# First attention of a two-block transformer step: GpSimd multiplies the softmax weights of each head by the reciprocals of their sums, VectorE computes the reciprocals

## The diff under test

`head_normed` on DVE keeps the reciprocals, which now release a new semaphore `a_r`. The two multiplications go to GpSimd's program, between its early DMAs and `post(0, ...)`; the second of them releases `a_n`, for which PE's `head_turn` waits as before. The wait of DVE for its own reciprocals is gone.

```diff
+        a_r = sem("a_r")
...
             gp.dma_start(gain_b[:], a["norm_mix_post"][0].partition_broadcast(P)).then_inc(gain_in, 16)
+            for g in range(H1):
+                m = st1[:, g % 2, :]
+                pool.wait_ge(a_r, g + 1)
+                for i, c in ((0, slice(0, P)), (1, slice(P, 384))):
+                    x = pb1[:, g % 2, c]
+                    ins = gp.tensor_scalar(x, x, m[:, 4 + i:5 + i], None, ALU.mult)
+                ins.then_inc(a_n, 1)
             for i in range(TT):
                 post(0, i)
...
                 m = st1[:, g % 2, :]
                 v.wait_ge(a_e, g + 1)
-                chain(ve.reciprocal(m[:, 4:6], m[:, 2:4]))
-                for i, c in ((0, slice(0, P)), (1, slice(P, 384))):
-                    x = pb1[:, g % 2, c]
-                    ins = ve.tensor_scalar(x, x, m[:, 4 + i:5 + i], None, ALU.mult)
-                ins.then_inc(a_n, 1)
+                ve.reciprocal(m[:, 4:6], m[:, 2:4]).then_inc(a_r, 1)
```

## The computation

```python
s_own = jnp.einsum('bhqd,bhkd->bhqk', q_blk, k_own).astype(f32) - slopes[:, None, None] * dist_own
s_own = jnp.where(dist_own >= 0, s_own, -jnp.inf)
...
p = jax.nn.softmax(scores, axis=-1).astype(v_blk.dtype)
...
o = o.transpose(1, 0, 3, 2, 4).reshape(bsz, seq, H * dh)
return o @ w_o
```

## Baseline

| | us |
|---|---|
| median of 3 runs | 991.74 (991.13 to 991.87) |
| the profiled execution | 992.34 |
| its span, first to last instruction | 990.2 |
| PE busy | 973.7 (98%) |
| DVE busy | 729.6 (74%) |
| ACT busy | 533.6 (54%) |
| POOL busy | 119.6 (12%) |
| PE's share of the chain that ended last | 83% |
| granted TensorE clock | 1.00 |

### Profiler output for the unedited kernel

The page is one execution under the profiler, slowest core; times in us unless marked ns, Lnnn a source line. Parts: engine busy times, 40 slices in busy tenths (PEclk is TensorE's granted clock), DMA queues, the critical chain, the costliest instruction groups (busy, mean ns, idle before and its releaser), DMA issues.

```text
span 990.2 us, 14879 instructions
## 1 busy us (share of the span) xinstructions
PE 973.7 (98%) x5465; PEld 799.6 (81%) x5465; DVE 729.6 (74%) x1086; ACT 533.6 (54%) x774; POOL 119.6 (12%) x142
## 2 busy tenths in 40 slices
PE   9999999999999999999999999999999999999998
PEld 6888888888887888888788888878877788888886
DVE  5788777786678879878788686989768876545454
ACT  6546474454456676874534343466287654434341
POOL 1000100000001001761200000014913110000000
PEclk9999999999999999999999999999999999999999
DMA  9992589799746978016899889648240338656551
GB/s 343 384 354 71 190 302 366 272 360 375 255 139 209 394 267 338 2 43 198 242 367 374 319 297 337 231 155 286 86 171 2 129 86 282 198 178 190 191 165 48
DMA packets 113795, 227.66 MB, mean 230 GB/s; under 512 B 5040, under 2 KB 58560, under 8 KB 113744
## 3 DMA queue, kind: packets, MB, share of 16 engines
q1 hardware_dynamic: 112192, 222.34, 63.1%
q0 software_dynamic: 1408, 4.54, 2.0%
q10 hardware_dynamic: 144, 0.10, 0.1%
HBM read 225.90 MB, written 1.06 MB: 229 GB/s over the span
## 4 chain that ended last, share of the span: by engine, by line
PE 83%; DVE 6%; DMA 3%; issue 3%; ACT 2%; POOL 1%; SPq 1%; DVEq 0%; ACTq 0%; POOLq 0%
PE psum L2044 79%; DMA arena<-in_k_dist 1%; DMA raw<-in_ffn_w_in 1%; PE psum L2729 1%; PE psum L2584 1%; DVE arena L1417 1%; DMA raw<-in_attn_w_qkv 1%; PE psum L2447 1%; PE psum L2063 1%; PE psum L2658 1%; DVE arena L1468 1%; DVE wlo L1349 0%; DVE adaw L1370 0%; DVE arena L1394 0%; POOL adaw L686 0%
## 5 line engine op out<-in xcount | busy, mean ns | idle before, releaser
L1349 DVE TENSOR_TENSOR wlo<-raw,whi 128x2048 fp32r<-128x2048 f32 (+1 forms) x155 | 307.9, 2002 | 137.3 <-ACT whi L806 137.0
L2044 PE MATMUL psum<-whi,xhi 128*128 128x512 f32 x888 | 350.2, 396 | 1.9 <-ACT xhi L861 1.0
L2044 PE MATMUL psum<-wlo,xhi 128*128 128x512 f32 x888 | 343.3, 390 | 0.0
L806 ACT CAST whi<-raw 128x2048 fp32r<-128x2048 f32 (+1 forms) x156 | 261.0, 1682 | 149.6 <-PE psum L2044 101.5
L2044 PE MATMUL psum<-whi,xlo 128*128 128x512 f32 x888 | 337.0, 390 | 0.0
L2044 PEld LDWEIGHTS psum<-whi,xhi 128*128 128x128 f32 x888 | 166.9, 188 | 37.4 <-issue 2.1
L2044 PEld LDWEIGHTS psum<-whi,xlo 128*128 128x128 f32 x888 | 166.7, 188 | 35.6
L2044 PEld LDWEIGHTS psum<-wlo,xhi 128*128 128x128 f32 x888 | 167.0, 188 | 33.1
L1370 DVE SCALAR_TENSOR_TENSOR adaw<-adaw,crow 128x1024 f32<-128x1024 f32 x112 | 131.9, 1221 | 3.5 <-DMA adaw<-in_ada_w 3.3
L2044 PE MATMUL psum<-whi,hhi 128*128 128x512 f32 x296 | 115.5, 390 | 0.1
L2044 PE MATMUL psum<-whi,hlo 128*128 128x512 f32 x296 | 115.3, 389 | 0.0
(11 more groups left out here) (287 smaller groups left out, 989.0 us busy)
## 6 DMA issues: line engine op xcount, KB each, us to landing
adaw<-in_ada_w SPq DMA_DIRECT2D x48, 1024.0 KB, 6.9
raw<-in_ffn_w_in SPq DMA_DIRECT2D x88, 512.0 KB
raw<-in_ffn_w_out SPq DMA_DIRECT2D x44, 512.0 KB
raw<-in_w_up SPq DMA_DIRECT2D x16, 1024.0 KB
raw<-in_w_down SPq DMA_DIRECT2D x16, 1024.0 KB
raw<-in_hgrn_w_in SPq DMA_DIRECT2D x16, 1024.0 KB
raw<-in_attn_w_qkv SPq DMA_DIRECT2D x10, 1024.0 KB
adaw<-in_kv_ada_w SPq DMA_DIRECT2D x8, 1024.0 KB, 8.7
```

The lines of the kernel that those rows point to most:

```text
L806: sc.copy(whi[:, s, 0:width], raw[:, s, 0:width]).then_inc(hi_ready[s], 1)
L1349: ve.tensor_tensor(wlo[:, s, 0:width], raw[:, s, 0:width], whi[:, s, 0:width].bitcast(F32), ALU.subtract).then_inc(lo_ready[s], 1)
L2044: return te.matmul(dst, lhsT, rhs, start=start, stop=stop, skip_group_check=open_)
```

## Forecast, written ahead of the run

PE, busy 98%, bounds the kernel, with a ring over three engines in the heads. Losses of 0.06 us at head 1 and 0.32 at head 5 make 0.38: 991.74 + 0.38 = 992.1 us, range 990.9 to 993.7.

## Timing with the edit

The edit hardly moved the run time (+0.15%).

The changed kernel took 993.32 us (median of 22 runs) beside 992.05 us for the kernel before (22 runs, one of them an outlier of 5098 us). The ratio of the two is 1.0015 with a 95% interval of 1.0009 to 1.0021: about 1.5 us slower (the medians alone are 1.27 us apart), which lies within the 0.2% that count as no change. The forecast had 0.38 us. Of the 1.2 us between its 992.1 and the 993.32, 0.3 belongs to the kernel before, whose median was 991.74 when the forecast was made. Its range holds the time and its direction is right, but the loss is nearly four times as large as forecast. That factor is what the rest of this text explains.

A forecast was written before the change was run, and what follows sets the result against it.

The forecast's parts named there:

- pair p: Time of GpSimd's two multiplications per head, 128x128 and 128x256: taken as 0.93 us, with ends 0.40 and 1.22.
- the sum: Loss at heads 1 and 5 together: 2p - 1.48, or 0.38 us at p = 0.93; 3p - 2.92 if p exceeds 1.45.
- What bounds the kernel: Whole kernel: PE is busy 98% of the span, so only time in which PE waits can be won.
- a ring over engines: In the heads: row minima, exponentials, `head_high` and low part over three engines set each turn, 2.31 us.
- What the removal gives: Heads on DVE: some 4.0 us less work, worth nothing inside the ring; wait for ACT grows from 0.17 to about 0.65.
- The prediction's own sign of being wrong: A pair over 1.45 us, turns shorter than 2.31, or a difference that arises behind 98 us.
- the lower price: GpSimd's pair near line rate: 384 columns in 0.32 us plus dispatch, putting the sum at or below zero.
- The first place, head 1,: Transposes of head 1 start at 80.37 + p; the ring starts p - 0.87 = 0.06 us later.
- The room of the turns behind it,: Turns behind head 1: the way over PE takes 3.18 + p of 4.63 us; nothing more lost up to p = 1.45.
- GpSimd too slow: Rival: p over 1.45, PE holds up the ring every turn, loss 3p - 2.92; about 994.8 us, chance 0.07.
- The second place, head 5: Where PE leaves the ring: the values of head 4 start p - 0.61 = 0.32 us later.
- The collision: Rival at head 7: weight splits on DVE hold up GpSimd's multiplications; 1.8 us late in all, 993.5 us, chance 0.14.

The follow-up runs named there:

- first block alone: Against the changed kernel, GpSimd scales only the 128x128 block of each head and DVE the 128x256 block: 992.67 us (0.9995).
- two operands: Changed kernel with GpSimd multiplying by a two-operand instruction, the reciprocals' column broadcast as second operand: 995.42 us (1.0020) and 994.84 us (1.0011).
- scaled twice (another path): Changed kernel with a GpSimd multiplication by the constant 1.0 ahead of each of the two: 1003.64 us (1.0103).
- the experiments on the ring: Kernel before, DVE taking the low part one turn later: 992.63 us (0.9997); then at the turn's end, reciprocals first from turn 7: 992.71 us (0.9996).
- Made alone: Only heads 6 and 7 scaled on GpSimd, heads 0 to 5 on DVE as in the kernel before: 993.05 beside 993.08 us (0.9998).
- The second measurement: The changed kernel run once more, unedited, beside the two-operand version on one chip: 995.94 us (1.0023).

## Afterwards

### Why the prediction was right and where it was wrong

| kernel | pair p, us | loss by the sum | loss of the heads |
|---|---|---|---|
| first block alone | 0.76 | 0.04 | 0.06 |
| two operands, two runs | 0.97 | 0.46 | 0.46, 0.44 |
| the change, two runs | 1.50 | 1.58 | 1.65, 1.68 |
| scaled twice (another path) | 3.08 | 6.3 | 7.26 |

*What bounds the kernel* was right: a ring over engines, with PE full behind it. The shift made in the heads is still there at 424 us.

*What the removal gives* was right for this order: nothing. The wait for ACT went to 0.74, where 0.65 was forecast. The reason given, that DVE has room in each turn, holds only while the low part closes the ring; the experiments on the ring show the room vanish once it does not.

*The failed step is the size of p.* The prediction bounded it from above by two-operand instructions, 0.49 + 0.73 = 1.22, "for an operation with one tensor operand", and took 0.93. The operation with one operand is the slower one on this engine: 1.50 with a column, 1.47 with a constant, 0.97 with two operands at the same place and size. The nearest row in kind, 16 columns in 0.64, had been there, but it says nothing of the cost of a column. The prediction's own sign of being wrong, a pair over 1.45 us, was met. The Trainium skill (GPSIMD Engine Reference, section 4.1) has one-input work on GpSimd at about line rate and two-input work about twice as slow as on VectorE; here the one-input pair took 1.50 us, beside 0.55 on DVE, and the two-input one 0.97, so the lower price that the prediction noted by that page, at or below zero, falls too.

*The first place, head 1,* was right but for p. At p = 1.50 the transposes should start at 80.37 + 1.50 = 81.87, and 0.17 later since the heads began 0.17 later: 82.04. They started at 82.03. (The hand-over from POOL to PE took 0.04 us, where 0.08 had been taken.)

*The room of the turns behind it,* 1.45, was right as well. p = 1.50 is just over it, and PE waits 0.38 us at 86.78. From row minima to those two turns later the sum gives 3.18 + 1.50 = 4.68 us; DVE's row minima at 84.37 and 89.11 are 4.74 apart, where the ring of before took 4.63. So what happened is the beginning of the rival *GpSimd too slow*. It was given 0.07 and 994.8 us at p = 2.0. Its bound for 0.2%, p = 1.64, was not reached.

*The second place, head 5*: POOL's pair and DVE's low part end within 0.1 us of each other, so the row at 91.53 names DVE. That pair started at 89.97 and took 1.50, to 91.47; DVE's low part ran from 91.09 for 0.42, to 91.51. In the program these transposes wait for POOL's semaphore and not for that low part. From the row minima of head 6 to the first product it is 92.48 - 89.11 = 3.37 us, before 90.66 - 88.13 = 2.53: 0.84 lost, where p - 0.61 gives 0.89. By place the heads' 1.65 us are 0.70 up to the row minima of head 4, 0.11 in the two turns behind them and 0.84 here; the sum has 0.63, 0.05 and 0.89.

*The collision* went as forecast: `split(1)` at 93.82 stretched head 7's pair to 3.46, the second multiplication got in ahead of `split(2)` at 97.25, and the transposes at 99.08 have no wait. Made alone, it cost nothing: 6.56 us from the first product to these transposes, with it and without.

*The rest* was nearly right: the loss goes through to the end, less 0.3 us that a wait for weights takes back at 492 us and some 0.3 behind it, which was not traced. The sum with the measured p gives 1.58 us, and the whole time shows 1.5 (0.9 to 2.1). The second measurement, on another chip, has 1.0013 to 1.0033, so that 0.2% lies inside both intervals: that the loss is under 0.2%, as forecast, is likely from the first and not settled (at like clock the second has 1.5 and 2.1 us, as above). The range held the time because it reached to the collision, not for the reason given.

### What to carry to other kernels

Time the very instruction on the engine that is to get it, in the form it will have: one with fewer operands need not be the quicker. A trip over a third engine is paid at the places where the queue behind it has no room, so count them, and start the trip as early as its inputs allow (0.47 instead of 1.65 us here). Work taken off an engine pays only if that engine bounds the loop: the same instruction cost 0.46 us in one order of DVE's steps and was worth up to 1.0 in another. And where the clock differs between executions, compare whole times at like clock.

### What the runs showed of the hardware

- On GpSimd the f32 multiplication of 128x128 and 128x256 took 1.50 us by a column, 1.47 by a constant and 0.97 by a broadcast second operand.
- GpSimd's pair took the same 1.50 to 1.51 us with DVE idle and with DVE's row minima, copies and low parts beside it, which read PSUM; beside a split with both operands in SBUF it took 3.46, and 2.94 with two operands.
- Behind waits of PE of 2.35 to 2.64 us at 491 to 494 us the granted clock from 490 to 500 us was 0.83 in four executions, and some of the 128x512 products there took 0.63 in place of 0.39 us. In three others, with waits of 2.15 us at 493.17, 2.29 at 494.18 and 2.98 at 502.92 (from 500 to 510 us there), it stayed at 1.00, so the length of the wait alone does not decide it. Why those waits for weights differ from run to run stays open.
- Executions of the kernel before whose mean granted clock was under 0.999 took 994.84 us (median) on one chip, the others there 992.80; on another chip 994.54 and 992.84.
